# One encoder layer with PEER experts on one core: the V sums of the last two token tiles from a dense product over all experts, with gates scattered into a zeroed table

## The chip, the core and the metric

The kernel runs on one core of a Trainium2 chip. The metric is the device time of one execution in microseconds. Before the change three runs gave 3706.52 us in the median, from 3704.3 to 3709.48.

## The reference, cut to what matters

One layer of an encoder over 576 tokens (64 of a sample, 512 of a prompt), with D = 2048: a projection, chunked band attention and an S5 state space block side by side, an output projection, LayerNorm, then a PEER mixer and a last LayerNorm. All is float32. The change touches the mixer. It scores product keys for 8 heads, takes 16 experts of 16384 per head and sums over the 128 chosen ones of a token:

```python
def block(args):
    xt, it, gt = args
    a = jnp.einsum('td,tkd->tk', xt, u_tab[it])
    hid = (jax.nn.gelu(a.astype(jnp.float32), approximate=False) * gt).astype(xt.dtype)
    return jnp.einsum('tk,tkd->td', hid, v_tab[it])

x2 = _layer_norm(DN_ALPHA * x1 + ffn, ln2_g, ln2_b)
```

u_tab and v_tab have 16384 rows of 2048 numbers, 128 MB each; gt is a softmax over the 16 scores of a head.

## The kernel before

Tokens are cut into five tiles of at most 128 (tile 1 is the 64 tokens of the sample; two of its experts share a row). The engines run hand-written programs with semaphores; nothing is scheduled by a planner. A "row" is one gather of 128 table rows, one for each token of a tile (1 MB, an indirect DMA of POOL, L612, into a ring of up to six slots), and one DVE operation on it: for "u" a product with x1 that is summed into `dots` (L1377), for "v" a multiply-add into a sum (L1393). DVE's program interleaves rows with its other work by calls of rows(n). Tiles 0 to 2 take a u row and a v row for each of their experts (320 u rows and 320 v rows). The held sum or x1 of these rows stands in `acc`, which is PSUM.

Stages that matter here, in order:
- The g loop at the start builds the tables of the state space block in 32 steps. POOL makes a table, SP stores it to c_scratch (`ca_store`), g_scratch is stored beside it (`gt_store`), and POOL waits for a store four steps back. SP issues these and the weight loads in one queue.
- The second attention has 48 units. Per unit DVE does front(u+1) (scores plus bias and their minimum, L1195), a row, back(u) (L1203, L1204) and another row. PE's turn(u) (L1687) needs back(u), and front(u+1) waits for turn(u-1).
- Then 16 slabs of the output projection, LayerNorm 1 and 16 slabs of the query projection on PE (L1561), with rows on DVE beside them.
- Tiles 3 and 4 have a dense product in place of u rows, the U stage: 128 blocks of 128 experts. SP streams a block of the table (1 MB, `experts_in`, four buffers), PE makes 16 products of 256 columns (L1902; a float32 product has two records), ACT copies the 128 x 256 products out (L873), and SP stores two blocks at a time to expert_scratch (`products_out`). In this stage DVE finds the chosen experts of tiles 2, 3 and 4: for each of 8 heads `head` (top 16 twice), then `decode`, five rows between two heads.
- In the end POOL gathers, for each chosen expert of tiles 3 and 4, one product per token from expert_scratch (`e_products`, L621, 256 DMAs), ACT applies Gelu in chunks of 16, and 256 v rows follow, the even ones summed in `acc`, the odd ones in `low`. `ln2` then normalises each tile and SP stores it.

## Time and profile before

| | us |
|---|---|
| median of three runs | 3706.5 |
| lowest and highest | 3704.3, 3709.5 |
| span of the profiled execution | 3714.6 |
| DVE busy | 2764.5 (74%) |
| PE busy | 2464.5 (66%) |
| POOL busy | 1237.7 (33%) |
| bytes moved | 1332.41 MB, mean 359 GB/s |

The profile is of one execution. Its busy times are sums over the whole span; a stage with another limit than the span is read from windows. A row of a timeline or a group names line, engine, operation, what it writes and reads ("arena" is all of SBUF, "acc" and "low" are the two halves of PSUM), shapes and the count. Where an engine waited, the idle time before an instruction and what ended it stand in brackets.

### The profile page before, as it was taken

The numbers are of one execution on the slowest core, as the hardware profiler recorded it, in microseconds if no ns is written. First come the engines' busy times: TensorE is split into PE (matmuls) and PEld (weight loads), VectorE is DVE, ScalarE is ACT, GpSimd is POOL, SyncE is SP. The second block draws the span as 40 slices with busy tenths as digits, with TensorE's granted clock in tenths as the row PEclk, the third lists the DMA queues.
The fourth block names the chain that finished last, engine by engine and source line by source line (L and its number), as shares of the span: only waits on it lengthen the run. The fifth ranks groups of instructions, "written<-read, shape, count | busy, mean of one in ns | idle before, by whom it ended". The sixth has DMA issues, their size and how long they took to land.

```text
span 3714.6 us, 30313 instructions
## 1 busy us (share of the span) xinstructions
PE 2464.5 (66%) x11208; PEld 1898.9 (51%) x11208; DVE 2764.5 (74%) x3210; ACT 332.5 (9%) x832; POOL 1237.7 (33%) x1273
## 2 busy tenths in 40 slices
PE   7798799987965776969989999999978000000000
PEld 7687689544733454545577878777767000000000
DVE  5331220979989997787789889985557999999988
ACT  1212211000002221001010000000000000000000
POOL 2420000122123332222222223222222577777772
PEclk9899899998986667989999999999999555555555
DMA  8774355898999999989999999999999999999998
GB/s 248 223 230 124 136 189 187 272 391 331 353 391 344 410 409 383 422 358 397 422 422 423 423 423 423 423 418 423 423 384 410 409 400 408 409 410 383 393 373 350
DMA packets 296882, 1332.41 MB, mean 359 GB/s; under 512 B 69728, under 2 KB 135808, under 8 KB 145312
## 3 DMA queue, kind: packets, MB, share of 16 engines
q0 software_dynamic: 138624, 945.22, 63.1%
q1 hardware_dynamic: 125376, 371.83, 27.1%
q10 hardware_dynamic: 32736, 13.44, 1.4%
q8 instruction: 89, 1.46, 0.2%
q14 instruction: 57, 0.47, 0.0%
HBM read 1282.60 MB, written 57.20 MB: 361 GB/s over the span
## 4 chain that ended last, share of the span: by engine, by line
PE 34%; DMA 25%; DVE 19%; POOL 9%; issue 9%; ACT 1%; SPq 1%; ACTq 1%; DVEq 0%; POOLq 0%
PE low L1561 18%; DMA arena<-in_ut 16%; PE low L1902 10%; DVE arena L1377 6%; POOL arena L612 5%; POOL arena L621 5%; DVE acc L1393 4%; DMA arena<-in_peer_v,arena 3%; DMA arena<-in_w 2%; DMA arena<-in_peer_u,arena 2%; PE low L1635 1%; PE acc L1635 1%; DMA arena<-y_scratch_b 1%; DVE low L1393 1%; DVE arena L1195 1%
## 5 line engine op out<-in xcount | busy, mean ns | idle before, releaser
L1393 DVE SCALAR_TENSOR_TENSOR acc<-arena,acc 128x2048 f32<-128x2048 f32 x443 | 1042.9, 2354 | 266.1 <-DMA arena<-in_peer_v,arena 229.1
L1561 PE MATMUL low<-arena 128*128 128x192 f32 (+1 forms) x4096 | 1063.2, 419 | 102.1 <-DMA arena<-in_w 76.8
L1902 PE MATMUL low<-arena 128*128 128x256 f32 x4096 | 908.8, 383 | 103.3 <-DMA arena<-in_ut 103.2
L1561 PEld LDWEIGHTS low<-arena 128*128 128x128 f32 x4096 | 736.0, 195 | 378.4 <-DMA arena<-in_w 74.4
L1902 PEld LDWEIGHTS low<-arena 128*128 128x128 f32 x4096 | 781.3, 192 | 230.6 <-DMA arena<-in_ut 109.8
L612 POOL DMA_INDIRECT arena<-in_peer_v,arena x576 | 573.4, 995 | 909.2 <-DVE acc L1393 740.9
L1377 DVE SCALAR_TENSOR_TENSOR arena<-arena,acc 128x2048 f32<-128x2048 f32 x320 | 725.0, 2285 | 118.4 <-DMA arena<-in_peer_u,arena 110.9
L612 POOL DMA_INDIRECT arena<-in_peer_u,arena x320 | 320.0, 1000 | 1197.3 <-DVE arena L1377 862.4
L1393 DVE SCALAR_TENSOR_TENSOR low<-arena,low 128x2048 f32<-128x2048 f32 x126 | 296.6, 2354 | 29.6 <-issue 13.6
L621 POOL DMA_INDIRECT arena<-expert_scratch,arena x256 | 260.7, 1018 | 79.2 <-issue 79.2
L873 ACT COPY arena<-low 128x256 f32<-128x256 f32 x128 | 47.6, 372 | 957.5 <-DMA expert_scratch<-arena 635.3
L1687 PE MATMUL low<-arena 128*128 128x128 f32 x320 | 78.9, 403 | 72.3 <-DVE arena L1204 65.2
L1687 PEld LDWEIGHTS low<-arena 128*128 128x128 f32 x320 | 62.8, 283 | 121.1 <-DVE arena L1204 114.0
L1259 DVE MAX8 arena<-arena 128x8 f32<-128x128 f32 (+1 forms) x120 | 40.5, 338 | 97.8 <-ACT arena L847 94.8
L1195 DVE CUSTOM_DVE_ANT_0 arena<-acc,arena 128x128 f32<-128x128 f32 (+1 forms) x24 | 10.6, 447 | 114.4 <-PE acc L1665 78.5
L670 ACT COPY arena<-low 128x384 f32<-128x384 f32 (+1 forms) x80 | 34.3, 430 | 620.4 <-PE low L1561 598.5
L1109 DVE TENSOR_TENSOR arena<-arena 128x256 f32<-128x256 f32 x32 | 15.5, 484 | 99.1 <-PE acc L1608 98.6
L1240 DVE SCALAR_TENSOR_TENSOR arena<-arena,acc 128x2048 f32<-128x2048 f32 x2 | 4.6, 2289 | 98.3 <-PE acc L1748 98.3
L1671 PE MATMUL low<-arena 64*128 64x256 f32 (+2 forms) x96 | 66.8, 797 | 13.6 <-DVE arena L1195 9.6
L1713 PE MATMUL low<-arena 128*64 128x128 f32 x320 | 73.3, 388 | 0.0
L865 ACT ACTIVATE arena<-arena 128x16 f32<-128x16 f32 x16 | 3.5, 216 | 682.2 <-DMA arena<-expert_scratch,arena 391.6
L581 POOL TENSOR_TENSOR arena<-arena 128x288 f32<-128x288 f32 x32 | 22.6, 705 | 112.2 <-DMA c_scratch<-arena 83.1
(274 smaller groups left out, 1688.0 us busy)
## 6 DMA issues: line engine op xcount, KB each, us to landing
arena<-in_w SPq DMA_DIRECT2D x128, 1024.0 KB
arena<-in_ut SPq DMA_DIRECT2D x128, 1024.0 KB
expert_scratch<-arena SPq DMA_DIRECT2D x64, 256.0 KB
arena<-in_peer_v,arena POOLq DMA_INDIRECT x576
arena<-toeplitz_scratch SPq DMA_DIRECT2D x64, 128.0 KB, 4.1
arena<-c_scratch SPq DMA_DIRECT2D x64, 128.0 KB, 4.7
bias_scratch<-distance_scratch SPq DMA_DIRECT2D x1, 5120.0 KB, 23.2
x_scratch<-arena ACTq DMA_DIRECT2D x5, 1024.0 KB
```

The lines of the kernel that those rows point to most:

```text
L612: pool.indirect_dma_start(out=slot[j], out_offset=None, in_=a["peer_" + kind], in_offset=bass.IndirectOffsetOnAxis(ap=idx[:, t * KK + s:t ...
L621: pool.indirect_dma_start(out=dots[:, 3 * KK + e:3 * KK + e + 1], out_offset=None, in_=ascr, in_offset=bass.IndirectOffsetOnAxis(ap=idxe[: ...
L873: nc.scalar.copy(astg[j // 2 % 2].rearrange("p u (i t) -> p i u t", i=2)[:, j % 2], L[j % 4][:, 0:NSD].rearrange("p (u t) -> p u t", u=2)) ...
L1195: nc.vector.tensor_tensor_reduce(S[0:rows, 0:keys], src, bias, -1.0, HIGHEST, ALU.add, ALU.min, accum_out=stat[0:rows, 0:1]).then_inc(mn_r ...
L1377: stt(slot[j], slot[j], 1.0, acc[:, :], ALU.mult, ALU.mult, accum_out=dots[:, t * KK + s:t * KK + s + 1]).then_inc(used, 1)
L1393: stt(held, slot[j], wv_, held, ALU.mult, ALU.add).then_inc(used, 1)
L1561: ins = mm(L[n % 2][:, 0:width], wring[n % 2][:, k, :], rhs(k), start=k == 0, stop=k == KT - 1)
L1635: ins = mm(d, CAy[g % 8][hf(g2), r, :], Hs[hf(g2), r, g, 0:width], start=False, stop=r == 1)
L1671: ins = mm(L[u % 2][:, 0:n], qB[hf(hh), m, P * (j - 1):P * j], kT[hf(hh), m, TS:TS + n], start=True, stop=True)
L1687: ins = mm(L[2][:, P * k:P * k + P], S[:, P * k:P * k + P], dg, start=True, stop=True)
L1713: ins = mm(d, vs, PT[:, P * k:P * k + P], start=k == 0, stop=k == j)
L1902: ins = mm(L[j % 4][:, 0:NSD], ud[j % 4][:, k, :], lane(catB, k)[:, P:NB], start=k == 0, stop=k == KT - 1)
```

## The change

Tiles 3 and 4 no longer take v rows. Their sums are made as a dense product over all experts, W(expert, token) = Gelu(product) x gate, and y = W transposed times V:
- A table of gates, 128 blocks x 128 experts x 256 tokens, stands in DRAM. SP zeroes it in the g loop with 16 DMAs of 1 MB.
- ACT applies Gelu to all products of the U stage as it copies them out; expert_scratch is now laid out by block.
- The order of tiles in finding experts is 0, 1, 3, 4, 2. For tiles 3 and 4 DVE merges the gates of an expert that two heads of a token chose (128 operations of 128 columns per tile, `merge`), and POOL puts each of the 256 columns of gates into the table with an indirect DMA of 128 numbers (`put_gates`), three behind each gather from gather 348 on, with a wait for all earlier puts of the tile at every 16th.
- After the U stage a V stage: SP loads a block of peer_v (1 MB), of expert_scratch and of gates (128 KB each), DVE multiplies the last two (`gated_block`), PE makes 8 products of 512 columns into PSUM. The 190 rows from 450 on (of 640 instead of 896) run between the blocks. The blocks' first loads wait for all puts.
- Rows of tile 2 read and sum in x1f[2], which is SBUF, and no longer in acc.
- The second attention has one row per unit.

```diff
-EC = 16
-EAHEAD = 32
-NE = 2 * KK
+NT_D = NT - NGU
+ZCOL = 512
+NZERO = EB * NSD // ZCOL
+ZPART = 4
...
-        + [("v", 3, s) for s in range(KK)] + [("v", 4, s) for s in range(KK)])
...
+CHOSEN = [0, 1, 3, 4, 2]
+TURN = {t: k for k, t in enumerate(CHOSEN)}
+R_PUT = [348, 374]
+PUTS = 3
+R_S = 450
...
+                if g == 0:
+                    sp.wait_ge(zero_gates, 1)
+                if g < NZERO // ZPART:
+                    sp.dma_start(gate_scr.rearrange("(p k n) o -> p k (n o)", p=P, n=ZCOL)[:, ZPART * g:ZPART * g + ZPART],
+                                 zG.unsqueeze(1).to_broadcast([P, ZPART, ZCOL])).then_inc(gates_zeroed, 16)
...
+            def block_in(j):
+                if j >= 4:
+                    sp.wait_ge(ud_used, EB + j - 3)
+                sp.dma_start(Wd[j % 4], ascr[j]).then_inc(blk_got[j % 4], 16)
+                sp.dma_start(Gd[j % 4], gate_blk[j]).then_inc(blk_got[j % 4], 16)
...
-            sp.wait_ge(ud_used, EB)
+            for k in range(NT_D):
+                sp.wait_ge(put[k], 16 * KK)
+            for b in range(2):
+                sp.wait_ge(a_st[b], 16 * 2)
+            for j in range(4):
+                block_in(j)
+            for k in range(2):
+                experts_in(EB + 2 * k)
+                products_out(EB // 2 - 2 + k)
+                experts_in(EB + 2 * k + 1)
...
+            for j in range(4, EB):
+                experts_in(EB + j)
+                block_in(j)
+                if j == 8:
+                    early_sums()
...
-            def e_products(e):
...
+            def put_gates(e):
+                t = e // KK
+                if e % KK == 0:
+                    pool.wait_ge(merged, t + 1)
+                    pool.wait_ge(gates_zeroed, 16 * (NZERO // ZPART))
+                elif e % TOPK == 0:
+                    pool.wait_ge(put[t], 16 * (e % KK))
+                pool.indirect_dma_start(
+                    out=gate_scr, out_offset=bass.IndirectOffsetOnAxis(ap=idxe[:, e:e + 1], axis=0),
+                    in_=rowg[NGU + t][:, e % KK:e % KK + 1], in_offset=None).then_inc(put[t], 16)
...
+                for _ in range(PUTS):
+                    if at_put < NT_D * KK and i >= R_PUT[at_put // KK]:
+                        put_gates(at_put)
+                        at_put += 1
...
-                    nc.scalar.copy(astg[j // 2 % 2].rearrange("p u (i t) -> p i u t", i=2)[:, j % 2],
-                                   L[j % 4][:, 0:NSD].rearrange("p (u t) -> p u t", u=2)).then_inc(a_out, 1)
+                    nc.scalar.activation(astg[j // 2 % 2][:, j % 2, :], L[j % 4][:, 0:NSD], ACT.Gelu
+                                         ).then_inc(a_out, 1)
...
+            products(0, 24)
+            gates(3)
+            products(24, 48)
+            gates(4)
+            products(48, 72)
             gates(2)
+            products(72, EB)
...
+            def merge(t, lo, hi_):
+                w_ = wts[:, t * KK:(t + 1) * KK]
+                for s in range(lo, hi_):
+                    link(stt(same, eid[t], eid[t][:, s:s + 1], w_, ALU.is_equal, ALU.mult,
+                             accum_out=rowg[t][:, s:s + 1]))
...
+            def gated_block(j):
+                dve.wait_ge(blk_got[j % 4], 32 * (j // 4 + 1))
+                tt(Wd[j % 4], Wd[j % 4], Gd[j % 4], ALU.mult).then_inc(w_ready, 1)
...
                 rows()
                 back(u)
-                rows()
...
-            dve.wait_ge(score_out, 3)
+            dve.wait_ge(score_out, 5)
             for h in range(PH):
-                rows(5)
+                rows(3)
+                head(3, h)
+            decode(3, rows)
+            for h in range(PH):
+                rows(2)
+                head(4, h)
+                if h == 2:
+                    gate(3)
+                if h >= 3:
+                    merge(3, KK * (h - 3) // 5, KK * (h - 2) // 5)
+            decode(4, rows)
...
+            rows_to(R_S)
+            for j in range(4):
+                gated_block(j)
+            for j in range(4, EB):
+                rows_to(min(NR, R_S + (NR - R_S) * (j - 3) // (EB - 8)))
+                gated_block(j)
...
+            for j in range(EB):
+                pe.wait_ge(ud_in[j % 4], 16 * ((EB + j) // 4 + 1))
+                pe.wait_ge(w_ready, j + 1)
+                if j < EB - 4:
+                    for t in range(NT_D):
+                        for c in range(4):
+                            ins = y_mm(j, t, c)
+                    ins.then_inc(ud_used, 1)
```

Tile 2 follows tile 4 in the same pattern, with gate(4) and merge(4) in it, and 16 rows and gate(2) stand between it and rows_to(R_S).

## Rows read from the trace of the kernel before

**Rows 1.** Page, busy tenths in 40 slices of 92.9 us: PE and DMA.
```profile
PE   7798799987965776969989999999978000000000
...
DMA  8774355898999999989999999999999999999998
```
**Rows 2.** Windows by stage: us, busy us (instructions) by engine, PEclk, DMA share, GB/s.
```profile
1169.00:1433.50 264.50, 198.23 (x683) 128.21 (x682) 257.65 (x373) 64.42 (x159) 89.94 (x96) 0.62 1.00 403
1433.50:1882.40 448.90, 373.27 (x1232) 226.44 (x1233) 344.00 (x192) 38.87 (x73) 125.88 (x129) 0.92 0.97 396
1882.40:2880.00 997.60, 908.60 (x4096) 781.32 (x4096) 775.39 (x1038) 53.92 (x137) 252.94 (x248) 0.98 1.01 417
2880.00:3714.60 834.60, 0.20 (x1) 0.00 (x0) 764.25 (x357) 19.92 (x31) 563.85 (x561) 0.50 0.99 393
```
**Rows 3.** Page, costliest groups: line, engine, operation, count | busy us, mean ns | idle.
```profile
L1393 DVE SCALAR_TENSOR_TENSOR acc<-arena,acc 128x2048 f32<-128x2048 f32 x443 | 1042.9, 2354 | 266.1 <-DMA arena<-in_peer_v,arena 229.1
...
L621 POOL DMA_INDIRECT arena<-expert_scratch,arena x256 | 260.7, 1018 | 79.2 <-issue 79.2
```
**Rows 4.** Windows of PE lines L1902 (256 columns) and L1561 (384 columns) alone.
```profile
1900.00:1980.00 80.00, 80.00 (x373) 70.42 (x372) 1.00 1.02 422
...
1520.00:1600.00 80.00, 80.00 (x250) 47.14 (x249) 1.00 1.01 422
```
**Rows 5.** Windows of the g loop; landing of c_scratch stores (L382); the bias transfer.
```profile
60.00:100.00 40.00, 32.14 (x241) 27.15 (x240) 11.84 (x27) 6.88 (x24) 9.03 (x12) 0.87 1.02 292
100.00:120.00 20.00, 14.58 (x100) 12.27 (x98) 4.75 (x9) 3.93 (x14) 10.91 (x15) 0.74 0.40 124
120.00:140.00 20.00, 15.73 (x137) 13.09 (x138) 6.96 (x16) 4.14 (x15) 7.27 (x11) 0.91 0.99 336
...
DMA to landing us min/median/max: 3.4/6.1/11.6
...
bias_scratch<-distance_scratch SPq DMA_DIRECT2D x1, 5120.0 KB, 23.2
```
**Rows 6.** Timeline of the second attention: start us, us, engine, line, operation.
```profile
1307.67 0.71 PE L1687 MATMUL low<-arena 128*128 128x128 f32 x4 [0.72 <-DVE arena L1204]
...
1312.96 1.65 PE L1687 MATMUL low<-arena 128*128 128x128 f32 x6 [2.94 <-DVE arena L1204]
...
1315.03 0.69 DVE L1195 CUSTOM_DVE_ANT_0 arena<-low,arena 128x512 f32<-128x512 f32 x1
...
1315.64 2.28 DVE L1377 SCALAR_TENSOR_TENSOR arena<-arena,acc 128x2048 f32<-128x2048 f32 x1
...
1318.04 0.29 DVE L1204 TENSOR_SCALAR arena<-arena 128x128 f32<-128x128 f32 x1
```
**Rows 7.** Timeline of one head on DVE; line L1299: count, ns min/median/max.
```profile
1872.05 0.29 DVE L1259 MAX8 arena<-arena 128x8 f32<-128x128 f32 x1
...
1879.09 2.36 DVE L1393 SCALAR_TENSOR_TENSOR acc<-arena,acc 128x2048 f32<-128x2048 f32 x1 [0.21 <-DVE arena L1263]
...
L1299 DVE SCALAR_TENSOR_TENSOR arena<-arena x2: 355/355/355, 2273.2 to 2455.4; 128x128 f32<-128x128 f32 x2
```
**Rows 8.** Timelines of POOL: beside DVE with two SBUF operands, beside acc, back to back.
```profile
1641.18 2.35 DVE L1253 SCALAR_TENSOR_TENSOR arena<-arena 128x2048 f32<-128x2048 f32 x1
1641.54 2.79 POOL L612 DMA_INDIRECT arena<-in_peer_v,arena  x1 [1.55 <-DVE acc L1393]
...
1315.38 0.94 POOL L612 DMA_INDIRECT arena<-in_peer_u,arena  x1 [1.66 <-DVE arena L1377]
...
3100.54 0.95 POOL L621 DMA_INDIRECT arena<-expert_scratch,arena  x1 [0.30 <-issue]
3101.79 0.94 POOL L612 DMA_INDIRECT arena<-in_peer_v,arena  x1 [0.30 <-issue]
```
**Rows 9.** Window of row operations L1393 where nothing else is loaded.
```profile
3620.00:3690.00 70.00, 65.47 (x28) 0.50 1.01 420
```
**Rows 10.** Timeline of the end: the last row operation.
```profile
3697.50 2.36 DVE L1393 SCALAR_TENSOR_TENSOR low<-arena,low 128x2048 f32<-128x2048 f32 x1
```

More of the change, by code:

```diff
@@ L267, in build @@
         dots, wts = (at(FO + 640 + 640 * i, 640) for i in range(2))
-        idxe = at(FO + 1920, NE).bitcast(U32)
+        eid = {t: dots[:, t * KK:(t + 1) * KK] for t in range(NGU, NT)}
+        idxe = at(FO + 1920, NT_D * KK).bitcast(U32)
+        same = at(FO + 3556, KK)
         sh2 = at(FO + 2176, 256)
@@ L289, in build @@
         astg = [at(H2 + D + 2 * NSD * j, 2 * NSD).rearrange("p (u n) -> p u n", u=2) for j in range(2)]
+        blk_in = [at(o_, 2 * NSD).rearrange("p (u n) -> p u n", u=2) for o_ in (H5 + 1024, H5 + 1536, GWO, GWO + 512)]
+        Wd = [b_[:, 0, :] for b_ in blk_in]
+        Gd = [b_[:, 1, :] for b_ in blk_in]
+        Yd = [acc, low]
+        zG = at(GWO, ZCOL)
         vstage = at(H4, D)
-        x1f = [at(KO + 6144, D), at(H6, D), at(KO + 4096, D), at(WO, D), at(WO + D, D)]
+        x1f = [at(KO + 6144, D), at(H6, D), at(KO + 4096, D), at(H1, D), at(H3, D)]
         vsum = [at(XO, D), at(H6 + D, D), at(H2, D)]
@@ L886, in mixed_a @@
                     nc.scalar.copy(mixA[:, i, TS:TS + NA], src[:, 0:NA]).then_inc(slab_out, 1)
-            def even_out(t):
-                act.wait_ge(used, R_V3 + KK * (t - NGU) + KK - 1)
-                nc.scalar.copy(x1f[t], acc[:, :]).then_inc(halved, 1)
             mixed_a(N_MA)
@@ L1383, in one_row @@
                 wv_ = wts[:, t * KK + s:t * KK + s + 1]
-                two = t >= NGU
-                held = low[:, :] if two and s % 2 else acc[:, :]
-                if two and not s:
-                    dve.wait_ge(scaled, t - NGU + 1)
-                    stt(held, slot[j], wv_, x1f[t], ALU.mult, ALU.add).then_inc(used, 1)
-                elif s < (2 if two else 1):
+                held = x1f[2] if t == 2 else acc[:, :]
+                if s == 0 and t < 2:
                     ts_(held, slot[j], wv_, None, ALU.mult).then_inc(used, 1)
                 else:
-                    dve.wait_ge(used, i - 1 if two else i)
+                    dve.wait_ge(used, i)
                     stt(held, slot[j], wv_, held, ALU.mult, ALU.add).then_inc(used, 1)
@@ L1401, in one_row @@
                     dve.sem_inc(staged, 1)
-                elif t == 2:
-                    link(stt(x1f[2], x1f[2], ALPHA, acc[:, :], ALU.mult, ALU.add))
-                else:
-                    dve.wait_ge(halved, t - NGU + 1)
-                    link(tt(x1f[t], x1f[t], low[:, :], ALU.add))
             order = iter(range(NR))
@@ L1422, in ln2 @@
                 for c in range(4):
-                    ins = nc.vector.bn_stats(bns[0:n, c, :], y[:, 512 * c:512 * c + 512])
+                    part = slice(512 * c, 512 * c + 512)
+                    if t >= NGU:
+                        dve.wait_ge(y_part, 4 * (t - NGU) + c + 1)
+                        link(stt(y[:, part], y[:, part], ALPHA, Yd[t - NGU][:, part], ALU.mult, ALU.add))
+                    ins = nc.vector.bn_stats(bns[0:n, c, :], y[:, part])
                 link(ins)
@@ L1519, in _ @@
+            for h in range(PH):
+                rows(2)
                 head(2, h)
+                if h == 2:
+                    gate(4)
+                if h >= 3:
+                    merge(4, KK * (h - 3) // 5, KK * (h - 2) // 5)
             decode(2, rows)
-            rows_to(R_U2 + 4)
-            dve.wait_ge(score_out, 5)
-            for t in (3, 4):
-                for h in range(PH):
-                    rows(5)
-                    head(t, h)
-                decode(t, rows)
-            rows_to(R_V2)
@@ L1529, in _ @@
-            gate(2)
-            rows_to(R_V2 + KK // 2)
-            gate(3)
-            gate(4)
-            rows(4)
-            dve.wait_ge(early_in, 80)
-            dve.wait_ge(ln2_in, 32)
-            link(stt(x1f[0], x1f[0], ALPHA, vsum[0], ALU.mult, ALU.add))
-            rows()
-            s0 = slice(0, TS)
-            link(stt(x1f[1][s0], x1f[1][s0], ALPHA, vsum[1][s0], ALU.mult, ALU.add))
-            link(tt(x1f[1][s0], x1f[1][s0], vsum[2][s0], ALU.add))
-            rows()
-            ln2(0, 0, rows)
@@ L1543, in _ @@
-            rows()
-            ln2(1, 1, rows)
-            rows_to(R_V3 + 4)
-            ln2(2, 2, rows)
-            rows_to(R_V4 + 17)
-            ln2(3, 3, rows)
+            rows(16)
+            gate(2)
+            rows_to(R_S)
[4 more added lines that the diff above has]
+                gated_block(j)
+                if j == 40:
+                    dve.wait_ge(early_in, 80)
+                    dve.wait_ge(ln2_in, 32)
+                    link(stt(x1f[0], x1f[0], ALPHA, vsum[0], ALU.mult, ALU.add))
+                if j == 42:
+                    s0 = slice(0, TS)
+                    link(stt(x1f[1][s0], x1f[1][s0], ALPHA, vsum[1][s0], ALU.mult, ALU.add))
+                    link(tt(x1f[1][s0], x1f[1][s0], vsum[2][s0], ALU.add))
+                if j == 44:
+                    ln2(0, 0, rows)
+                if j == 48:
+                    ln2(1, 1, rows)
@@ L1549, in _ @@
             rows_to(NR)
+            dve.wait_ge(used, NR)
+            ln2(2, 2, nothing)
+            dve.wait_ge(late_in, 32)
+            ln2(3, 3, nothing)
             ln2(4, 4, nothing)
```

156 lines of the change are left out of this document (66 added, 90 removed).

## The prediction

> **What bounds the kernel now.** I read the page's slices first [rows 1]: from slice 8 on the DMA engines are full to the end, and TensorE stops at slice 31. The windows by stage [rows 2] give the four stretches that the change touches. In the second attention (1169 to 1433.5) DVE is busy 257.7 of 264.5 us. Between it and the first expert block (1433.5 to 1882.4) PE is busy 373 of 449 us. In the U stage (1882.4 to 2880) PE is busy 909 of 998 us and DMA is full. In the V stage (2880 to the end, 835 us) PE does nothing, DMA is full and POOL is busy 564 us. The costliest groups [rows 3] name what fills the last stage: L1393 with 443 instructions of 2354 ns, and 256 element gathers of L621 on POOL. The pace of PE is read where it doesn't wait [rows 4]: 373 records of 256 columns in 80 us, so 0.2145 us each; a product of two records is 0.43 us and a U block of 16 products 6.9 us.
>
> From here T stands for the start of the U stage (1882.4 before). From T to the end of the span are 1832 us before. The sum is made against the span of the profiled execution, 3714.6; the median of the runs is 3706.5, 8.1 lower, so I carry the difference over to the median. A measurement of this kernel can tell about 0.2% (7 us) from no change.
>
> **The zeroed table** adds 16 DMAs of 1 MB to SP's queue in the first 16 steps of the g loop, each ahead of the c_scratch and g_scratch stores of the next step, on which POOL waits. The memset is a fraction of a microsecond at the start and covered by the first loads. In that stretch [rows 5] the engines are full from 60 to 100 and 120 to 140 us and have room only between. The 5 MB bias transfer took 23.2 us, so 16.8 MB cost 74 us at its rate and 40 us at the 420 GB/s of [rows 4]; some 25 us of idle lie in 100 to 200. The first five stand ahead of the bias transfer and the store of step 4: 13 us at once. PE's slabs follow the loop in order, so a delay is passed on. The waits of DVE and POOL for the zeroes come 100 us and more after the last of them and cost nothing. I take 22 us; bounds 8 (idle covers the rest) and 40.
>
> **One row per unit in the second attention** takes 48 rows of 2.28 to 2.35 us off DVE [rows 6], 110 us if DVE stayed the limit. It doesn't: the row after back() covered PE's turn, and front(u+1) waits for turn(u-1). Now the cycle is turn, front, row, back. Turn is 1.65 us for six records at 1.2 GHz; at 2.4 GHz four took 0.71, so six about 0.9. From the start of front to the end of back are 3.3 us at the widest front [rows 6], 3.2 on the mean. With 0.2 of hand-over the cycle is 5.1 at the low clock and 4.4 at the high one, against 264.5 / 48 = 5.5. The granted clock there is 0.62 [rows 2]. The saving per unit is 0.45 to 1.2 us; with PE denser I take a mix, 42 us in all; bounds 22 and 58. The 48 rows aren't gone; they run later.
>
> The next stretch (449 us) keeps its rows and its 32 slabs, and in its long part PE runs without a gap [rows 4], so its length stays. **T moves by 22 - 42 = -20 us.**
>
> **The U stage** loses rows: 286 instead of 334 are done ahead of the first head. Rows of tile 1's u now fall into it, which the 8 slabs ahead of ACT's activated(1) cover; without that cover a slab of 10.3 us would wait. ACT, which now applies Gelu instead of a copy and changes between Gelu and Exp three times, is busy 54 of 998 us [rows 2], and four PSUM lanes let PE run 20 us ahead of it: covered. DMA needs 2.5 us per MB [rows 9], so 128 blocks, their stores and some 160 rows make 760 us of 886. So PE sets this stage: 128 x 6.9 = 884, with the first wait 886, against 998. Its end is T + 886.
>
> **When V may start** is decided elsewhere: SP waits for all 256 put DMAs, with the first W and gate blocks and the V loads queued behind that wait, and DVE reaches gated_block(0) only after row 450. I walk DVE and POOL there. A head took 7.0 us from its first MAX8 to the next row [rows 7]; decode is six operations over 2048 columns at 2.3 us, six rows and 2 us of small ones: 30. A merge is 0.36 us [rows 7] and a read of the accumulator of 0.08 partly under it, I take 0.40 (bounds 0.33 and 0.50), 51 us per tile. The first head began 10 us ahead of T [rows 7]; it now waits for all five scores, so I let DVE start with its first three rows at T - 13. Tile 3 takes 8 x (3 x 2.36 + 7.0) = 113 and 30, tiles 4 and 2 take 8 x (2 x 2.36 + 7.0) + 51 + 1 = 146 and 30 each. ACT waits for the logits after blocks 24, 48 and 72 (T + 166, 331, 497); they come at T + 130, 306 and 482: covered by 15 to 35 us. The heads of tile 2 end at T + 452, with row 354 next.
>
> POOL puts from gather 348 on, three puts behind each gather: 85.3 gathers. Only some 11 of these fit among the heads, where DVE frees a slot every 9 us. 74.3 gathers remain at T + 452. An indirect DMA takes POOL 0.95 us and 0.30 to the next [rows 8], a gather with its puts 5.0. Every 16 puts POOL waits until they have landed, with the next gathers queued behind it, and DVE waits for those. Stores to DRAM landed after 3.4 / 6.1 / 11.6 us [rows 5], of which 1.25 to 3.75 pass beside later work: 2 to 10 us per wait, I take 3.5, so 0.65 per gather. The Trainium skill (DMA: Bandwidth & Descriptors, Anatomy of one DMA) puts the fixed part of a DMA at about 2 us, mostly the receipt of the write; by that page a wait would be an estimated 0.75 and the forecast about 36 us less.
>
> There is one more cost. Rows of tile 2 read x1f[2] in SBUF instead of acc in PSUM. Where DVE reads two SBUF operands, the indirect DMA of POOL takes 2.79 us until that operation is over; beside a row on acc it takes 0.94 [rows 8]. From row 384 on each row is such an operation of 2.35 us, and in 6 us of POOL's work one of four issues meets it: 1.2 us on average (bounds 0, when it falls into a wait, and 2.4 when two are met). The Trainium skill (SBUF — State Buffer, Who interferes with whom) says that a DVE operation with two SBUF inputs and a GpSimd operation that reads SBUF exclude each other; rows agree. Without such a lock the forecast would be 59 us less.
>
> So 25 gathers at 5.65 (141) and 49 at 6.8 (333) end at T + 926. Rows 434 to 449 and the 7 MB that SP loads once the puts have landed are 16 x 2.5 [rows 9] and some 9 not hidden: **V starts at T + 975, PE idle for 89 us.** Bounds: 5.0 per gather and no wait, T + 824, then 16 rows at 4.1 (2.5 us at the 60% of DMA that U leaves): T + 890, idle 5; waits of 10 us and two issues blocked, T + 1090, idle 205. I take a value nearer to the low end because the long landings lie in stretches where DMA is full, which this one isn't.
>
> **The V stage.** PE does 8 products of 512 columns per block; from the pitch of 256 and 384 columns [rows 4] 16 x 0.43 = 6.9 us, 883 in all. DMA moves 1.31 MB per block and 1.58 rows: 3.1 + 3.96, with sums and stores 7.2 us. DVE needs 4.3 of it, POOL 2. DMA is thus the limit by a little: 120 x 7.2 + 8 x 6.9 = 919, less some 19 for four blocks and five rows that are loaded ahead: 900. Bounds 883 (PE alone) and 960 (7.7 us per block when the waits of DVE and PE for each other leave DMA idle). The end: before, 14.7 us lie behind the last row [rows 10]; after, the last quarter of one ln2 and the store, about 12.
>
> **Sum.** 886 + 89 + 900 + 12 = 1887 against 1832: +55. With T earlier by 20: +35. From 3706.5: **3742 us.** So 256 rows are removed and 110 us of rows taken out of the attention, and yet the time grows, because PE now has two stages of 885 us one after the other and POOL keeps them apart.
>
> **Rivals.**
> - *The puts fit under U.* Waits for landing and blocked issues fall on the same time, POOL makes 5.0 us per gather, V starts at T + 890: 80 us less, about 3662. For it: POOL is idle three quarters of the U stage before [rows 2], and stores landed in 3.4 us at best. Against it: heads leave it a late start, and 74 x 5.0 alone reaches T + 824. It ends on the other side; it decides from an idle of PE below about 45 us, that is a pace of 6.0 us per gather or less.
> - *The puts are slower still.* Small stores land late behind the gather that was issued just before, 10 us per wait, and two issues in each gather are blocked: idle of 170 and more, about 3825.
> - *The attention saves nothing* since the exposed turn takes the place of the row at the low clock: 42 us more, 3784; the 0.62 of clock speaks for it, that a busier PE got 0.92 in the next stretch [rows 2] against.
> - *V is bound by DMA* at 7.7 us per block: 60 us more, 3800. The even pace of the U stage when DMA was full speaks against.
>
> **How the numbers follow.** Forecast (idle of 50 to 150 us) 0.46, puts fit under U 0.30, puts slower still, alone or with one of the last two, 0.14; idle near 45 us, no difference, 0.10. All terms at their low ends make 3615, at their high ends 3955; leaving out less than 2 in 10 gives 3650 to 3830. The likeliest case alone spans 3705 to 3800. Faster 0.30, same 0.10, slower 0.60.
>
> **What would show it.** Right: PE's U stage lasts about 886 us, then a gap of some 90 us ahead of the first V product, in which DVE handles rows; POOL's indirect DMAs past row 384 show durations over 2 us; a V block takes 7.0 to 7.3 us; the attention takes 4.5 to 4.8 us per unit; the g loop ends some 20 us later. Wrong: no gap (puts done by T + 850), or a U stage well over 900 (ACT waiting for logits), or V blocks of 7.6 us and more.

## The result, and the profile after

| | us |
|---|---|
| before, median (with the runs beside the change) | 3705.4 |
| after, median of four runs | 3849.8 (3847.5 to 3853.2) |
| ratio | 1.0394, 95% interval 1.0379 to 1.0408 |
| span of the profiled execution after | 3851.4 |

The forecast was 3742 with a range of 3650 to 3830: slower, as expected, but by 144 us instead of 35, and outside the range.

Line numbers are now those of the kernel after. The page's slices answer to [rows 1]; a slice is 96.3 us:
```profile
PE   7789699978866879869999999999607999999998
...
DMA  8975355898996769989998888998679999999995
```
PE now works to the end, with a hole at slice 29 (the first slice is 0), and DMA, which had been full from slice 8 on, has gaps at slices 12 to 14 (second attention) and at 28 and 29. Windows by stage, after (columns as in [rows 2]): second attention, the stretch up to T, U, the hole, V.
```profile
1171.00:1407.00 236.00, 187.99 (x642) 117.53 (x640) 159.40 (x300) 66.08 (x161) 45.48 (x48) 0.63 0.69 243
1407.00:1868.70 461.70, 388.24 (x1294) 236.59 (x1294) 336.70 (x210) 44.27 (x82) 126.86 (x128) 0.91 0.94 382
1868.70:2754.80 886.10, 886.02 (x4096) 779.37 (x4096) 599.72 (x1351) 57.40 (x136) 403.46 (x350) 1.00 0.89 328
2754.80:2898.30 143.50, 0.01 (x1) 0.04 (x1) 69.51 (x62) 0.64 (x2) 102.59 (x72) 0.52 0.69 258
2898.30:3840.00 941.70, 896.31 (x2048) 391.82 (x2048) 526.61 (x427) 2.71 (x6) 354.74 (x185) 0.98 0.98 394
```
T is 1868.7. U is all PE (886.02 of 886.10). In the hole POOL is the busiest engine, 102.59 of 143.5 us. In V PE is busy 896 of 942 us and DMA is full. So from T to the end there are 886 + 143.5 + 942 + 11.5 = 1983 us where the forecast had 886 + 89 + 900 + 12 = 1887, and T came 13.7 us earlier, not 20. The two profiles are 136.8 us apart and the medians 144.4, since the profiled run before was some 9 us longer than the median.

The costliest groups that belong to the change, after (columns as in [rows 3]):
```profile
L672 POOL DMA_INDIRECT gate_scratch<-arena x256 | 299.3, 1169 | 134.7 <-issue 73.7
...
L1382 DVE TENSOR_TENSOR arena<-arena 128x256 f32<-128x256 f32 x128 | 53.9, 424 | 400.6 <-DMA arena<-gate_scratch 400.3
```
L672 are the 256 puts: 1169 ns on the mean, more than the 0.94 to 0.95 of [rows 8]. What POOL waits for between 2300 and 2900 us, after (cause: us in total, times, longest):
```profile
POOL gate_scratch L672 <- issue: 65.8, 216, 0.3
POOL gate_scratch L672 <- DMA gate_scratch<-arena: 56.0, 13, 7.3
```
Thirteen waits for a head's puts to land cost 56.0 us, 4.3 us each. And a stretch of the timeline, POOL beside DVE, after (answers to [rows 8]):
```profile
2560.89 0.98 POOL L672 DMA_INDIRECT gate_scratch<-arena  x1 [0.30 <-issue]
2561.30 2.29 DVE L1405 SCALAR_TENSOR_TENSOR arena<-arena 128x2048 f32<-128x2048 f32 x1 [4.11 <-DMA arena<-in_peer_u,arena]
...
2562.18 2.26 POOL L672 DMA_INDIRECT gate_scratch<-arena  x1 [0.30 <-issue]
...
2564.74 0.97 POOL L672 DMA_INDIRECT gate_scratch<-arena  x1 [0.30 <-issue]
2565.78 2.29 DVE L1405 SCALAR_TENSOR_TENSOR arena<-arena 128x2048 f32<-128x2048 f32 x1 [2.19 <-DMA arena<-in_peer_u,arena]
2566.02 2.91 POOL L660 DMA_INDIRECT arena<-in_peer_u,arena  x1 [0.31 <-issue]
```
L1405 here has "arena<-arena": both operands are SBUF. The put issued at 2562.18 lasts until 2564.44, after the row that began at 2561.30 has ended (2563.59); the gather issued at 2566.02 ends at 2568.93, after the next one (2568.07). Those issued while no such row runs take 0.97 or 0.98; the put of 2560.89, which went out 0.41 us ahead of the row of 2561.30, is one of these.

### The profile page after: what moved, and what is told of

It reads as the page before. It is cut to its first block, busy times and chain, and to the rows that moved or that the text cites. A ratio compares the mean times of both kernels' runs of the same rounds, so it can differ in the third digit from the quotient of the medians.

```text
span 3851.4 us, 34751 instructions
## 1 busy us (share of the span) xinstructions
PE 3341.0 (87%) x13256; PEld 2289.3 (59%) x13256; DVE 2307.3 (60%) x3582; ACT 320.9 (8%) x810; POOL 1236.1 (32%) x1017
## 4 chain that ended last, share of the span: by engine, by line
PE 36%; DVE 26%; DMA 22%; POOL 9%; issue 4%; SPq 1%; ACT 1%; ACTq 0%; DVEq 0%; POOLq 0%
PE low L1595 13%; DMA arena<-gate_scratch 9%; PE acc L1942 7%; PE low L1942 7%; POOL gate_scratch L672 6%; DVE arena L1405 6%; DVE acc L1417 5%; DMA arena<-in_peer_u,arena 4%; POOL arena L660 3%; DVE arena L1374 2%; DMA arena<-in_peer_v,arena 2%; DMA arena<-in_w 2%; PE low L1721 2%; DMA gate_scratch<-arena 2%; DVE arena L1284 1%
## 5 line engine op out<-in xcount | busy, mean ns | idle before, releaser
L1595 PEld LDWEIGHTS low<-arena 128*128 128x128 f32 x4096 | 740.4, 196 | 375.8 <-DMA arena<-in_w 73.2
L1936 PE MATMUL low<-arena 128*128 128x256 f32 x4096 | 886.0, 380 | 7.4 <-DMA arena<-in_ut 7.4
L1936 PEld LDWEIGHTS low<-arena 128*128 128x128 f32 x4096 | 779.4, 190 | 113.8 <-issue 7.5
L660 POOL DMA_INDIRECT arena<-in_peer_v,arena x320 | 453.9, 1418 | 942.7 <-DVE acc L1417 549.4
L1942 PE MATMUL acc<-arena 128*128 128x512 f32 x1024 | 473.8, 607 | 188.9 <-DVE arena L1382 188.9
L1417 DVE SCALAR_TENSOR_TENSOR acc<-arena,acc 128x2048 f32<-128x2048 f32 x190 | 447.3, 2354 | 168.9 <-DMA arena<-in_peer_v,arena 139.1
L1405 DVE SCALAR_TENSOR_TENSOR arena<-arena,acc 128x2048 f32<-128x2048 f32 x192 | 436.1, 2285 | 72.4 <-DMA arena<-in_peer_u,arena 68.1
L1942 PEld LDWEIGHTS acc<-arena 128*128 128x128 f32 x1024 | 197.3, 195 | 448.1 <-issue 447.8
L1942 PE MATMUL low<-arena 128*128 128x512 f32 x1024 | 459.8, 592 | 0.0
L1405 DVE SCALAR_TENSOR_TENSOR arena<-arena 128x2048 f32<-128x2048 f32 x128 | 291.4, 2289 | 251.2 <-DMA arena<-in_peer_u,arena 251.2
L672 POOL DMA_INDIRECT gate_scratch<-arena x256 | 299.3, 1169 | 134.7 <-issue 73.7
L1942 PEld LDWEIGHTS low<-arena 128*128 128x128 f32 x1024 | 194.6, 190 | 245.0 <-issue 245.0
L1417 DVE SCALAR_TENSOR_TENSOR arena<-arena 128x2048 f32<-128x2048 f32 x128 | 300.4, 2347 | 5.4 <-DVE arena L1367 0.4
L1721 PEld LDWEIGHTS low<-arena 128*128 128x128 f32 x320 | 60.5, 273 | 94.9 <-DVE arena L1225 86.3
L1374 DVE SCALAR_TENSOR_TENSOR arena<-arena 128x128 f32<-128x128 f32 x256 | 90.1, 352 | 10.2
```

Of the source, the lines that this page charges most:

```text
L660: pool.indirect_dma_start(out=slot[j], out_offset=None, in_=a["peer_" + kind], in_offset=bass.IndirectOffsetOnAxis(ap=idx[:, t * KK + s:t ...
L672: pool.indirect_dma_start(out=gate_scr, out_offset=bass.IndirectOffsetOnAxis(ap=idxe[:, e:e + 1], axis=0), in_=rowg[NGU + t][:, e % KK:e % ...
L1374: link(stt(same, eid[t], eid[t][:, s:s + 1], w_, ALU.is_equal, ALU.mult, accum_out=rowg[t][:, s:s + 1]))
L1405: stt(slot[j], slot[j], 1.0, x1f[2] if t == 2 else acc[:, :], ALU.mult, ALU.mult, accum_out=dots[:, t * KK + s:t * KK + s + 1]).then_inc(u ...
L1417: stt(held, slot[j], wv_, held, ALU.mult, ALU.add).then_inc(used, 1)
L1595: ins = mm(L[n % 2][:, 0:width], wring[n % 2][:, k, :], rhs(k), start=k == 0, stop=k == KT - 1)
```

## The experiments

All runs are of one core. T, U, the idle of PE between U and V, V and the span are read from each profile as above, in us. "c" stands for versions that put several edits together. Times with an interval were taken in several rounds beside the kernel before; the other runs were taken once.

| run | T | U | PE idle | V | span |
|---|---|---|---|---|---|
| after | 1868.7 | 886.0 | 143.5 | 941.6 | 3851.4 |
| e1 x1 in PSUM | 1881.5 | 885.9 | 89.1 | 940.6 | 3808.6 |
| e2 puts in turns | 1870.9 | 885.7 | 105.5 | 947.5 | 3821.2 |
| e3 no puts | 1870.6 | 911.6 | 0.5 | 935.0 | 3729.3 |
| e4 W and gates first | 1857.9 | 886.3 | 148.9 | 942.8 | 3847.4 |
| e5 rows to the end of V | 1875.7 | 885.9 | 143.1 | 938.0 | 3854.2 |
| e6 62 rows left out | 1867.7 | 885.8 | 141.9 | 929.8 | 3836.8 |
| e7 two rows per unit | 1900.5 | 886.2 | 115.5 | 942.0 | 3855.6 |
| e8 zeroes behind weights | 1859.7 | 885.8 | 138.4 | 942.5 | 3837.9 |
| e9 sums in U | 1869.7 | 915.1 | 120.9 | 925.9 | 3843.1 |
| e10 zeroes in a gap | 1853.7 | 885.8 | 142.8 | 944.5 | 3838.3 |
| e11 sums in the gap | 1864.6 | 886.0 | 139.6 | 934.2 | 3835.9 |
| e12 the same, 62 rows left out | 1872.2 | 886.1 | 154.7 | 889.4 | 3813.9 |
| c1 | 1864.9 | 886.5 | 79.2 | 941.2 | 3783.4 |
| c2 | 1866.5 | 972.7 | 9.9 | 936.5 | 3797.1 |
| c3 | 1892.5 | 909.4 | 0.5 | 938.9 | 3752.8 |
| c4 | 1880.4 | 909.6 | 0.5 | 902.6 | 3704.6 |
| c5 | 1872.0 | 914.3 | 6.4 | 893.2 | 3697.4 |

T differs by some 8 us to either side between kernels that are the same up to there (row 0 ended between 683.4 and 700.4 in them), so spans are compared by stage and not as a whole.

### Why V starts late: e1, e2, e3

**e1**, the u rows ahead of V read x1 from `acc`:
```diff
                     dve.wait_ge(x1p_in, 16)
+                    place(2, x1f[2])
...
-                    stt(slot[j], slot[j], 1.0, x1f[2] if t == 2 else acc[:, :], ALU.mult, ALU.mult,
+                    stt(slot[j], slot[j], 1.0, x1f[2] if i >= R_S else acc[:, :], ALU.mult, ALU.mult,
...
-            pe.wait_ge(staged, 2)
+            pe.wait_ge(used, R_S)
```


> u rows 384 to 449 of tile 2 read x1 from acc (PSUM) as the other rows do, after one copy of it (2.3 us). Theory lock (DVE operations with two SBUF operands hold POOL's indirect DMAs): rows 384 to 432 go from 7.05 to about 6.1 us each, the V stage starts 45 to 55 us earlier (PE idle about 95 instead of 143.5), span near 3800. Rival (POOL's issue and the landing waits alone set the pace): V starts within 10 us of before, span near 3850.

POOL's groups between 2490 and 2840 us (columns as in [rows 3], with every releaser), after:
```profile
L672 POOL DMA_INDIRECT gate_scratch<-arena x148 | 192.0, 1298 | 74.4 <-issue 42.7 <-DMA gate_scratch<-arena 31.7
L660 POOL DMA_INDIRECT arena<-in_peer_u,arena x51 | 69.1, 1355 | 15.6 <-issue 15.6
```
and in e1:
```profile
L672 POOL DMA_INDIRECT gate_scratch<-arena x154 | 150.0, 974 | 90.7 <-DMA gate_scratch<-arena 46.3 <-issue 44.5
L660 POOL DMA_INDIRECT arena<-in_peer_u,arena x67 | 64.7, 966 | 40.4 <-DVE arena L1406 24.8 <-issue 15.6
```
The mean of an indirect DMA falls from 1298 and 1355 ns to 974 and 966. Rows 384 to 432 took 286.4 us instead of 338.7 (5.97 each, not 7.06), and V started at T + 974.9 instead of 1029.5: 54.6 us. The edit changes only the place of one DVE operand (with one copy for it, and what PE waits for at the start of V), so the lock is shown.

**e2**, the puts of the two tiles in turns, so that a head's landing is waited for behind 16 puts of the other tile:
```diff
+PUT_HEADS = [(0, 0), (0, 1)] + [x for h in range(2, PH) for x in ((1, h - 2), (0, h))] + [(1, 6), (1, 7)]
...
-                    if at_put < NT_D * KK and i >= R_PUT[at_put // KK]:
-                        put_gates(at_put)
+                    if at_put < NT_D * KK and i >= (R_PUT[0] if at_put < 2 * TOPK else R_ALT):
+                        put_gates(*PUT_ORDER[at_put])
```


> The puts go out in turns, one head of tile 3 and one head of tile 4, so that a head's landing is waited for only after 16 puts of the other tile; nothing else changes. Theory landing waits: of 60.9 us that POOL waits for landings some 45 go, V starts 40 to 50 us earlier, span near 3805. Rival (the waits fall into time in which POOL would have waited for a slot anyway): V starts within 10 us, span near 3850.

POOL's wait for landings between 2300 and 2900 us in e2:
```profile
POOL gate_scratch L675 <- DMA gate_scratch<-arena: 4.0, 1, 4.0
```
Of 56.0 us 52 are gone, and V starts 38 us earlier: most of each wait was on the path, not all. In e1 on the other hand the same wait grew from 56.0 to 69.7 us: what one cause gives up, another takes in part.

**e3** leaves the puts out.
```diff
-                pool.indirect_dma_start(
...
+                pool.sem_inc(put[t], 16)
```


> Leaves the 256 indirect puts of the gates out (the table stays zero, so the sums of tiles 3 and 4 lack their experts). Theory puts (they alone hold rows 354 to 449 and with these the V stage): row 449 is done before the U stage ends, PE idle 10 to 20 us instead of 143.5, span about 3720 to 3730 with the V stage still 940. Rival (the rows are held by the full DMA engines beside U, or the first loads of V set its start): PE idle over 60 us, span over 3765.

Windows of U and of V in e3, and of 250 us of U in which rows run beside it (columns as in [rows 2]):
```profile
1870.60:2782.20 911.60, 890.49 (x4096) 777.70 (x4096) 671.72 (x1417) 57.42 (x136) 172.91 (x166) 1.00 0.92 365
2782.70:3717.70 935.00, 895.52 (x2048) 391.63 (x2048) 523.27 (x422) 2.81 (x7) 357.92 (x183) 0.98 0.98 391
...
2450.00:2700.00 250.00, 231.31 (x1054) 198.54 (x1053) 144.48 (x126) 12.69 (x33) 61.28 (x65) 1.00 1.02 423
```
Without puts PE is idle for 0.5 us, as the first theory had it: they hold V's start. But U takes 911.6 us instead of 886. Rows 384 to 448 come every 4.0 us beside it and fill DMA, and PE waits for blocks of the table. In the kernel after, U ran at PE's pace also because the puts kept the rows back. No expectation had this.

### Why V takes 942 us: e4, e5, e6, e9, e11, e12

**e4**, the loads of W and gates ahead of the block of peer_v:
```diff
-                experts_in(EB + j)
                 block_in(j)
+                experts_in(EB + j)
```


> In the V stage SP issues the two 128 KB loads of W and gates of a block ahead of the 1 MB load of peer_v instead of behind it. Theory queue order (PE waits for the gates that land 16 us after issue behind the 1 MB): V stage 942 becomes 900 to 920, span 3810 to 3830. Rival (DMA is full at 394 GB/s and sets V whatever the order): V stage within 10 us of 942, span within 10 us of 3850.

V 942.8: the order doesn't matter, the rival held.

**e5** (`(EB - 8)` becomes `(EB - 4)` in the spread of rows):

> The 190 rows of the V stage are spread over blocks 4 to 127 instead of 4 to 123, so that fewer blocks are left for PE alone at the end. Theory DMA (V runs at the pace at which 414 GB/s bring blocks and rows until the last row, and then PE runs its last 7 blocks alone in 48 us while DMA idles): rows end later, the time after the last row shrinks to some 30 us, V 942 becomes 915 to 930. Rival (PE and DVE wait for each other, and DMA is full only by chance): V within 6 us of 942.

V 938.0, within the rival's bound: the last row ended 13 us later against T, and the last blocks then waited for their gates behind it, once for 14 us. **e6**:

> Leaves the last 62 v rows of tile 2 out (its sum is not complete); the others keep their places, so that the blocks from about 85 on have no rows beside them. Theory DMA: a block with rows takes 7.3 to 7.4 us, one without 6.85 to 6.9 with no wait of PE in the last 35 blocks; V 942 becomes 915 to 925, DMA share there about 0.5. Rival (waits between DVE and PE hold V whatever DMA moves): 7.2 us and more per block also without rows, V 935 or more.

V 929.8. By the starts of PE's products (worked out over eight blocks each) blocks 24 to 87 took 7.0 to 7.5 us and blocks 88 to 111, behind the last row, 6.87 each: rows beside a block make it slow, but 12 us are less than the 17 to 27 expected, and one stop stands in all these runs near block 10. It has a place of its own. The timeline of SP's queue and PE behind block 8, after:
```profile
2936.67 0.42 SPq L566 DMA_DIRECT2D arena<-x_scratch  x1
...
2938.77 0.60 SPq L570 DMA_DIRECT2D arena<-v_scratch  x1
...
2957.89 8.38 SPq L561 DMA_DIRECT2D arena<-gate_scratch  x1
...
2975.47 0.42 DVE L1382 TENSOR_TENSOR arena<-arena 128x256 f32<-128x256 f32 x1 [19.86 <-DMA arena<-gate_scratch]
...
2976.04 2.90 PE L1942 MATMUL acc<-arena 128*128 128x512 f32 x3 [13.33 <-DVE arena L1382]
```
Five loads of `early_sums` (3.5 MB) enter the full queue at 2936.7; 21 us later the issue of a gate block is held for 8.38 us, DVE waits 19.86 us for gates and PE 13.33. **e9** moves them:
```diff
-                if j == 8:
-                    early_sums()
...
+                if j == 96:
+                    early_sums()
```


> SP loads the five early sums (3.5 MB) at block 96 of the U stage instead of behind block 8 of the V stage; nothing else changes. Theory burst (the 13.9 us stop of PE behind block 10 of V comes from these loads in SP's queue): the stop goes, blocks 8 to 16 take 7.1 instead of 8.9 us each, V 942 becomes 926 to 932, span 3836 to 3842. Rival (the stop belongs to the start of V, where rows and blocks begin together): it stays over 8 us, V 938 or more.

The stop is gone and V takes 925.9, as the theory said. But U took 915.1. What PE waited for from T on in e9:
```profile
PE acc L1942 <- DVE arena L1382: 153.4, 18, 120.9
PE low L1936 <- DMA arena<-in_ut: 33.2, 2, 25.8
```
One wait of 25.8 us for a block of U: `early_sums` begins with a wait of SP for the stored sum of tile 1, which POOL stores behind gather 389. It landed at T + 669, and the loads of U were queued behind that wait. **e11** puts the loads behind the last block of U:

> The five early sums are loaded behind the last load of the U stage and ahead of SP's wait for the puts, where SP has nothing else to do and PE is idle, so that nothing queues behind them. Theory burst: V 924 to 930 instead of 942, no stop over 8 us behind block 10, U 886, V starts within 6 us of T + 1030; span 3830 to 3840. Rival (what V loses is only moved ahead of it): V starts 10 us or more later.

U is 886.0 again and the stop is gone, but V is 934.2: 7 us less, not 12 to 18. **e12** then takes rows away as well:

> As the kernel with the early sums in the gap, and leaves the last 62 v rows of tile 2 out (its sum is not complete), the 128 rows that stay in V spread over its whole length (two LayerNorm 2 steps 20 blocks later). Theory DMA: a block then needs 1.31 MB and 1.07 rows, 5.9 us at 414 GB/s, so PE sets the pace at 6.87 us: V 885 to 897. Rival (waits of PE for DVE's product of W and gates, whatever DMA does): V 910 or more.

Window of V in e12, and what PE waited for there (the longest of the two waits is the one ahead of V):
```profile
2912.90:3802.30 889.40, 883.19 (x2048) 390.55 (x2048) 385.52 (x365) 2.72 (x6) 143.72 (x123) 0.99 0.89 340
```
```profile
PE acc L1941 <- DVE arena L1381: 160.9, 2, 154.7
```
889.4, with one stop of 6.2 us in all of V (160.9 less 154.7), where PE needs the last four blocks at once. With 1.07 rows per block PE doesn't wait; with 1.58 it loses 45 us (e11) or 52 (after). So the rows' load on DMA is the limit of V, and the burst is 7 to 16 us of the loss. The bytes say the same. In V at full share DMA moves 414 GB/s (after):
```profile
3000.00:3100.00 100.00, 99.52 (x233) 43.90 (x232) 56.54 (x60) 0.00 (x0) 41.23 (x23) 1.00 1.02 414
```
At that rate the 1.31 MB of a block and its rows take 7.2 us with 1.58 rows, 7.0 with 1.5, 6.8 with 1.45 and 5.9 with 1.07. Up to the last row PE took 7.19 us per block in e9 and 7.25 in e11 (1.58 rows), 6.99 in c4 (1.5), 6.91 in c5 (1.45) and 6.88 in e12 (1.07). That is near the slower of DMA's pace and PE's own 6.87 in each.

### The attention and the zeroes: e7, e8, e10

**e7**:
```diff
                 back(u)
+                rows()
...
-            rows(53)
+            rows(37)
...
-                rows(3)
+                rows(1)
                 head(3, h)
```
(and one row for two in the other heads)

> Two rows per unit again in the second attention; in exchange the stretch ahead of the heads has 16 rows less and the 24 heads have one row each instead of 3, 2 and 2 (32 less), so that row 354 still follows the heads. Theory row (the second row of a unit held the attention because DVE was its limit): from row 0 to T 1213 us again instead of 1177 (+36). The heads end 70 to 80 us earlier against T, the puts follow them, V starts at T + 950 to 965, PE idle 65 to 80; span 3805 to 3820. Rival (the attention became shorter for another reason, as the clock or the loads): row 0 to T stays under 1190, span under 3795.

From the first unit's front to the last's: 255.9 us before, 229.6 after, 256.3 in e7. The rest of the stretch ahead of T was 462.5 before, 454.2 after and 455.7 in e7. So the second row is worth 26 us in the attention itself; from row 0 to T are 1177 us after and 1207 in e7, of the 1213 expected. V started later than expected, at T + 1002. DVE's longest wait in the heads in e7:
```profile
DVE arena L1354 <- ACT arena L898: 51.5, 2, 41.9
```
ACT's Exp stands behind blocks 24 and 48, and the shorter heads waited for it.

**e8** issues each zeroing DMA behind a weight load of the first output projection, **e10** all 16 together at 415 us (the diff of e10):
```diff
-        zG = at(GWO, ZCOL)
+        zG = at(FO + 1664, ZCOL)
...
             weights(N_MA, 2)
+            sp.wait_ge(zero_gates, 1)
+            for g in range(NZERO // ZPART):
...
             sp.wait_ge(cat_ready, 2)
```


> The 16 DMAs that zero the table are issued one behind each weight load of the first output projection (near 550 to 690 us, where the DMA engines move 180 to 200 GB/s), from zeros in a place that is free until then, instead of in the g loop. Theory place (they cost 22 us because they stand in a full stretch and in a queue that the loop waits for): row 0 ends at 665 to 675 instead of 691.6, span 3825 to 3832. Rival (16.8 MB cost the same wherever they stand, as the weights behind them come late): row 0 ends at 685 or later, span over 3843.

> The 16 DMAs that zero the table are issued together at about 415 us, behind the first two weight loads of the output projection, where SP waits until 455 us and the DMA engines move 80 GB/s; zeros lie in a place that is free until then. Theory place (in the g loop they hold its stores, behind each weight load they hold the next one, since two buffers leave no slack): the g loop ends at 205, the slabs run as before the change, row 0 ends at 665 to 678, span 3825 to 3838. Rival (16.8 MB take 40 us of DMA that somebody waits for, here the tokens and keys behind them): row 0 ends at 685 or later.

Windows at 400 to 550 us in e8 (columns as in [rows 2]):
```profile
400.00:460.00 60.00, 41.77 (x222) 38.55 (x221) 12.44 (x31) 17.28 (x40) 0.00 (x0) 0.86 0.42 156
460.00:550.00 90.00, 73.50 (x416) 68.08 (x415) 3.51 (x4) 5.63 (x26) 0.00 (x0) 0.98 0.94 307
```
and in e10:
```profile
400.00:460.00 60.00, 31.18 (x165) 28.26 (x166) 13.11 (x35) 18.21 (x43) 0.00 (x0) 0.81 1.00 386
460.00:550.00 90.00, 88.85 (x509) 83.35 (x508) 9.89 (x9) 8.18 (x33) 0.00 (x0) 0.98 0.53 180
```
The g loop's last turn comes at 204.7 before, 228.5 after, 205.9 in e8 and 207.1 in e10. In e8 the cost comes back in the next stage (PE 73.50 of 90 us instead of 88.85), where two weight buffers leave no slack; row 0 ends at 687.1, within the spread of the kernels that keep the zeroes in the g loop, as the rival said. In e10 some 10 us come back at once (31.18 instead of 41.77), and row 0 ends at 677.5, 14 us earlier than after and outside that spread (676.6 and 670.2 in c4 and c5, which use the same gap). The theory of place holds in part.

### Put together: c1 to c5

c1 joins e1 with puts that start early, six per gather from gather 338 among the heads, then four in turns. c2 adds e8, the sums of e9 and V from row 445.

> Rows 384 to 449 on acc, and the puts spread: six per gather for six heads of tile 3 from gather 338 on, while the heads of tile 2 are sought, then in turns with tile 4, four per gather from 356 on. If put issue, landing waits and the lock are all that holds the V stage, the last put lands near T + 715, rows then take 4 us each beside U's loads (as without puts), row 449 ends at T + 915 to 935, PE idle 20 to 50 us, U stage 886 to 905, span 3745 to 3775. Rival (more puts among the heads hold the heads, since each row there waits behind its gather): row 352 ends at T + 470 or later and PE idle is over 80 us.

> As the kernel with early puts, and the zeroes moved to the first output projection, the early sums to the U stage, the V stage from row 445 on. If the four causes add up: T at 1850 to 1860, PE idle under 30 us, V 925 to 935, span 3700 to 3725, that is no slower than 0.5% against the kernel before the change. Rival (DMA is what is left over: what is saved ahead of V comes back as rows that V and U must carry): V 945 or more, span over 3735.

c1 took 3785.2 us in one run: the last put was at T + 762 (715 expected), and V still waited for rows that come every 3.8 us beside U (PE idle 79.2); the heads ended 24 us later. c2 is at 3803.8, 1.0270 (1.0252 to 1.0288) of the kernel before: worse than c1, since rows came later than in e9 (row 383 ended at T + 679, not 626) and SP's wait for the sum of tile 1 now held U until it took 972.7. The theory that the causes add up fell there.

c3 is c2 with two rows per unit and ACT's Exp moved forward; c4 is c3 with the zeroes of e10 and the 16 rows that e7 had taken from ahead of the heads; c5 shifts three small things.

> As the kernel with all moves, with two rows per unit in the second attention and one row per head, and ACT's three Exp placed behind blocks 14, 38 and 62 so that the heads don't wait for them. Theory (rows given up in the attention were worth 0.6 us each there, but 2.5 us of full DMA later, so giving them back pays): T 30 us later, the heads end near T + 380, PE idle 0 to 10 us, U 890 to 910, V 925, span 3690 to 3720. Rival (the rows that are left ahead of tile 2's choice are the same, so DMA idles among the heads and the 30 us are lost): span 10 us or more above the kernel with all moves.

> As the kernel with all moves and two rows per unit, with the zeroes in the gap at 415 us, the 16 rows ahead of the heads kept (DVE was idle for some 50 us there), puts and V 16 and 15 rows later (V from row 460). If the runs so far add up: 20 us from the zeroes, 15 rows x 2 to 2.5 us = 30 to 38 off V's DMA, span 3690 to 3715, within 0.5% of the kernel before the change. Rival (the zeroes only move their cost, and row 460 is later than the end of U): PE idle 30 us or more, span over 3735.

> As the kernel with two rows and the gap, with three further shifts: V from row 466 instead of 460, six of the sixteen zeroing DMAs between the loads of the first attention's head pairs and ten in the gap, and the stores of the first two outputs behind block 100 of V instead of 80. Theory: six rows less for V's DMA (10 to 14 us of its 902.6 over PE's 881), 6.5 us of the stop at block 82, some 5 us of the 10 that the first slabs of the output projection lost: span 3680 to 3695, 0.3 to 0.6% under the kernel before the change. Rival (V is at PE's pace and U at DMA's, so what V sheds lengthens the time before it): PE idle 10 us or more between the stages, span 3700 or more, no difference from before.

c3: 3758.2, 1.0153 (1.0128 to 1.0178). c4: 3709.2, 1.0011 (1.0000 to 1.0023). c5: 3705.6, 0.9993 (0.9981 to 1.0005): no difference from the kernel before. c4 came out as expected; c3 missed its 3690 to 3720 (T and V were both longer than in c4), and c5 its 3680 to 3695: V fell by 9 us, and U and PE's idle time ahead of V grew by 11, which is the rival in kind. U and V in c5:
```profile
1872.00:2786.30 914.30, 893.48 (x4096) 781.15 (x4096) 592.07 (x1377) 57.39 (x137) 393.97 (x389) 0.99 0.88 325
2792.70:3685.90 893.20, 884.93 (x2048) 390.65 (x2048) 487.92 (x390) 2.72 (x6) 315.08 (x168) 0.99 0.97 389
```
PE is busy in 1778 of 1814 us. What is left are two stages near PE's pace, and with them the change gives as much as it costs.

## Why the prediction was right and wrong

- **Two PE stages one after the other, POOL keeping them apart: right.** U took 886.1 (886 said), PE's idle was POOL's doing (e3: 0.5 us without puts), the tail was 11.5 (12). That U is PE's alone is so only while puts keep the rows back (e3, 911.6): the U term was right in part by luck.
- **The zeroed table: the size was right.** Row 0 ended 22.3 us later (22 said), the g loop's last turn 23.8; the spread of row 0 makes this good to some 8 us.
- **One row per unit: mis-sized.** The attention gave 26 us, the next stretch, costed at nothing, 8 (what shortened it is not shown); together with the zeroes T moved by 13.7 and not 20. The "mix" of two clocks (42 us) was too good: the granted clock stayed at 0.63, and a unit took 4.9 us on the mean (236 us for 48, by the window), single ones 4.0 to 6.9 from front to front, where the prediction had 5.1 at the low clock, 4.4 at the high one and 4.5 to 4.8 as its sign. Its 0.9 us for six records at the high clock was small, too: four in 0.71 make six in 1.07. One of the longer units:
```profile
1291.09 0.69 DVE L1216 CUSTOM_DVE_ANT_0 arena<-low,arena 128x512 f32<-128x512 f32 x1 [1.85 <-PE low L1721]
...
1294.10 0.29 DVE L1225 TENSOR_SCALAR arena<-arena 128x128 f32<-128x128 f32 x1
...
1294.45 1.65 PE L1721 MATMUL low<-arena 128*128 128x128 f32 x6 [0.46 <-DVE arena L1225]
...
1296.24 0.69 DVE L1216 CUSTOM_DVE_ANT_0 arena<-low,arena 128x512 f32<-128x512 f32 x1 [1.85 <-PE low L1721]
```
This is a unit of the attention after, front to front, with the row between front and back left out (compare [rows 6]).
- **V's start: the term that failed first, 89 us said, 143.5 measured.** The last put went out at T + 969.5 instead of 926, and the step from there to V took 60 us and not 49 (rows 432 to 448 took 3.6 us each, not 2.5; why isn't shown). Of the 43 us ahead of the last put 16 are a late start, which the walk put at nothing. It let POOL run freely from the end of the heads, T + 452. The last merge ended at T + 462, and gather 359 then waited for the slot of row 354, behind the first operations of decode, until T + 468:
```profile
2330.47 0.35 DVE L1374 SCALAR_TENSOR_TENSOR arena<-arena 128x128 f32<-128x128 f32 x1
...
2334.25 2.36 DVE L1417 SCALAR_TENSOR_TENSOR acc<-arena,acc 128x2048 f32<-128x2048 f32 x1
...
2336.88 2.77 POOL L660 DMA_INDIRECT arena<-in_peer_v,arena  x1 [11.54 <-DVE acc L1417]
```
From there to the last put POOL took 501 us, and the walk had 474. All three prices were right in kind and low in size: the 298 operations of POOL took 74 us more than 0.97 each, where the lock was priced at 59 (6 of the 74 beside decode, which the walk left out; in e1 those 6 are all that is left); their bare pitch made 376 us and not 370; eleven landing waits made 51.5 and not 48. The rest is rounding (5.65 + 1.2 was taken as 6.8). The lock was priced at the middle of its bounds, the waits nearer to their low end, for a reason that did not hold ("the long landings lie in stretches where DMA is full"): waits of 6.3 and 6.5 us stand between 2600 and 2840, where DMA's mean share was 0.71.

  The Trainium skill (DMA: Bandwidth & Descriptors, Anatomy of one DMA) puts the fixed part at about 2 us, from which the prediction had estimated a wait of 0.75; the trace has 4.3 us per wait on the mean, so the measurement decides. That a DVE operation with two SBUF inputs and a GpSimd one that reads SBUF exclude each other (the Trainium skill, SBUF — State Buffer, Who interferes with whom) agrees with e1: 54.6 us.
- **V's length: the second term that failed, 900 said, 942 measured.** The limit was named rightly (DMA, "by a little") and its pace of 7.2 us per block nearly so: up to the last row PE took 7.31 per block, 7.19 in e9, where the burst of the early sums (7 to 16 us) is gone; a sum of averages left out that loads come in bursts. The last row ended 894 us after V's start, at block 122, and 48 us followed. The forecast had 845 (120 blocks, less 19 us for blocks loaded ahead) and 55. So of the 49 us some 13 are the pace and some 15 the two blocks more, and the 19 us weren't there; why not is not settled. e12 shows what is left with fewer rows and without the burst: 889.
- **The rivals.** Of the three that raise the time two, slower puts and V bound by DMA, were each partly true, and at once. A chance of 0.14 held them alone or together, but the range ended at 3830, short of their sum.

## What to carry to other kernels

Where a stage is fed by a queue of one engine, price that queue by its whole pitch (issue, gap, wait, lock), and ask when it can begin: a start 16 us late and several small errors of the same sign made 54 us here. Work that is taken from a stretch (48 rows of the attention) goes where other limits hold: there it saved 26 us, later each row cost up to 2.5 us of full DMA (1 MB at the 420 GB/s of [rows 9]), and giving it back was part of the only versions that came level. A load that is moved "where the engines are idle" takes its wait along: look at what stands behind it in its queue (e8, e9, c2) before its bytes.

## What the runs showed of the hardware

- A DVE operation with both tensors in SBUF held the indirect DMAs that POOL issued while it ran until it ended, scatters (2.26, 2.36, 2.82 us instead of 0.97) as well as gathers (2.91 beside a row, 2.77 beside decode's product L1310); with one of them in PSUM both took 0.97 again (e1).
- Rows of 1 MB beside the stream of U took 4.0 us each, and U itself 3% more time, at 422 to 423 GB/s (e3); in V, with its 128 KB loads, the same full share moved 414 GB/s.
